# Eight-core streaming encoder: first loads in one GpSimd queue, and places of their own for the pool states, the mask and the v rows

## The diff under test

GpSimd's queue takes the first loads in this order: V, Z, the mask, the gating weights (`wTm`, `wTs`, before part of EC), U, x of tile 1, the rest of EC, OA, OB, x of tiles 2 and 3. It starts on `xe` instead of on x of tile 0. x of tile 0 comes in two halves with a semaphore each. z's states are copied to `acc` by ScalarE and stored from there, the mask goes to a part of `nrs`, the v rows to the buffers of the squares (`sqb`). VectorE makes the first three sums of squares (`first_sums`) in place of GpSimd. The masking of the gating weights, the v rows, and the squares of tile 1 come later in the program order; in layer 2 the norms of tiles 3 and 4 move by one tile.

```diff
+    gmask = nrs[:].bitcast(BF16)[:, 1024:1280]
...
+    half = {(0, "xe", 0): 0, (0, "mix", 0): 1, (0, "mix", 1): 0}
+    def sums_of(l, which, j):
+        return DSUM if (l, which, j) in ((0, "xe", 0), (0, "mix", 0), (0, "mix", 1)) else PAD
+    def ZST(g):
+        return acc[:, g * 60:(g + 1) * 60]
 
     def x_event(l, which, k, j):
...
+        if l % 2 == 0:
+            return j + 2 if j in (1, 2) else None
...
-            w.wait_ge(PAD, (l, which, j, KC - 1))
+            w.wait_ge(sums_of(l, which, j), (l, which, j, KC - 1))
...
-            if j == 0:
-                norm(l, "mix", mix_norm_of(l, 0))
+            if late:
+                norm(l, "mix", 1)
...
+                slab_wait((l, "EC"))
...
+                if (l, which, j) == (0, "mix", 0) and k >= 4:
+                    ready = [(XIN0B, 0)]
+                square((l, which, j, k), (sums_of(l, which, j), (l, which, j, max(k, 1))), xs(k, c0, n), n, ready)
...
+            if l % 2 == 0 and which == "ffn" and j == 0:
+                w.wait_ge(DMX, (l, "wmask", 1))
...
-                if j > 0 and nxt is not None:
+                if j > 0 and nxt is not None and (l, nxt) != (2, 3):
+                    if gi == 0:
+                        w.wait_ge(OV, (l, 1))
...
-                if j == 0 and g >= 2:
-                    w.wait_ge(ZO[g - 2], (l, 0))
-                if j == 1:
-                    w.wait_ge(ZO[g + 2 if g < 2 else g], (l, 0))
...
+                w.wait_ge(*((DSUM, (0, "mix", 0, KC - 1)) if l == 0 else (PAD, (l, "mix", 3, KC - 1))))
+                act.activation(out=segs(ZST(g), 4), in_=segs(PS(b, TS, c0=HALO - Z0[l]), 4)[:, :, 49:64],
+                               func=AF.Copy).then_inc(*AEV.inc((l, "zst", g)))
                 act.activation(out=segs(ZEXT(q, 0, 316), 4)[:, :, 15:79], in_=segs(PS(b, TS, c0=HALO - Z0[l]), 4),
                                func=AF.Copy).then_inc(*AEV.inc((l, "z", j, g)))
...
-            if late:
-                squares(l, "mix", 1, range(KC))
...
-                        w.wait_ge(OV, (l, c - 1 - (ng - 2)))
+                        w.wait_ge(DMX, (l, "vf", j, c - 1))
...
-            if j == 0:
-                rstd(l, "mix", nxt)
+            if late:
+                w.wait_ge(OV, (l, 1))
+                squares(l, "mix", 1, range(KC))
+                rstd(l, "mix", 1)
...
+        def first_sums(which, j, before):
+            n = norm_span(0, which, j)[1]
+            hf = half[(0, which, j)]
+            for k in range(1, KC):
+                w.wait_ge(SQ, (0, which, j, k))
+                if k > 1:
+                    w.wait_ge(DSUM, (0, which, j, k - 1))
+                elif before is not None:
+                    w.wait_ge(DSUM, (*before, KC - 1))
+                if j == 1 and k == 1:
+                    w.wait_ge(ZO, (0, 0))
+                if j == 1 and k == KC - 1:
+                    w.wait_ge(GRP, (0, "xe", "sq", 0))
+                dve.tensor_tensor(out=ACB(hf, n) if k == KC - 1 else acc[:, 0:n], in0=SQB(0, n) if k == 1 else acc[:, 0:n],
+                                  in1=SQB(k % 2, n), op=ALU.add).then_inc(*DSUM.inc((0, which, j, k)))
...
-                if g >= 2:
-                    w.wait_ge(ZO[g - 2], (l, 0))
-                elif l > 0:
+                if l > 0 and g < 2:
...
-                    w.wait_ge(DMX, (l, "wmask", 1))
...
+            def mask_weights():
+                w.wait_ge(GM, l)
+                for v in range(2):
+                    wv = WMT(l, v, 0, 1024).rearrange("p (h i) -> p h i", h=8)
+                    mk = gmask[:, v * 128:(v + 1) * 128].unsqueeze(1).broadcast_to([P, 8, 128])
+                    dve.tensor_tensor(out=wv, in0=wv, in1=mk, op=ALU.mult).then_inc(*DMX.inc((l, "wmask", v)))
+            def v_row(q):
+                v = SQB(q, 512)
+                w.wait_ge(LNT, l)
+                w.wait_ge(DMX, (l, "vf", j, ng - 2 + q))
+                dve.tensor_tensor(out=v, in0=v, in1=MXF(0), op=ALU.mult).then_inc(*DMX.inc((l, "vg", q)))
+                w.wait_ge(DMX, (l, "vg", q))
+                dve.tensor_tensor(out=v, in0=v, in1=MXF(1), op=ALU.add).then_inc(*DMX.inc((l, "vrow", q)))
 
...
+                    w.wait_ge(*((DSUM, (0, "mix", 0, KC - 1)) if l == 0 else (PAD, (l, "mix", 3, KC - 1))))
+                    dve.tensor_scalar(out=SQB(gi - (ng - 2), 512), in0=BUF(gi), scalar1=mu, scalar2=rs, op0=ALU.subtract,
                                       op1=ALU.mult).then_inc(*DMX.inc((l, "vf", j, gi)))
...
+                if j == 0 and g == 1:
+                    mask_weights()
+            if j == 0:
+                v_row(0)
+                v_row(1)
...
-            if j == 0:
-                norm(l, "mix", mix_norm_of(l, 0))
+            if late:
+                first_sums("mix", 1, (0, "mix", 0))
...
-                    w.wait_ge(OV, (l, 1))
+                    w.wait_ge(DMX, (l, "vf", j, ng - 1))
...
+                if late and c == 1:
+                    norm(l, "mix", 1)
...
+        first_sums("xe", 0, None)
+        first_sums("mix", 0, (0, "xe", 0))
...
-                pool.dma_start(out=ring[:, b:b + 1024], in_=wTm_d[:, i * 1024:(i + 1) * 1024]).then_inc(*SLAB[s].inc(name))
-                pool.dma_start(out=ring[:, b + 1024:b + 2048], in_=wTs_d[:, i * 1024:(i + 1) * 1024]).then_inc(*SLAB[s].inc(name))
+                if l > 0:
+                    gating_weights(l)
...
+        def gating_weights(l):
+            i, b = l // 2, slot_base((l, "EC"))
+            pool.dma_start(out=ring[:, b:b + 1024], in_=wTm_d[:, i * 1024:(i + 1) * 1024]).then_inc(*GM.inc(l))
+            pool.dma_start(out=ring[:, b + 1024:b + 2048], in_=wTs_d[:, i * 1024:(i + 1) * 1024]).then_inc(*GM.inc(l))
...
+        def load_x(j):
+            c0, n = span(j, 0)
+            src = xin.rearrange("p (k t) -> p k t", k=KC)[:, :, c0:c0 + n]
+            dst = x_sb[:].rearrange("p (k t) -> p k t", k=KC)[:, :, c0:c0 + n]
+            pool.dma_start(out=dst, in_=src).then_inc(*XIN[j].inc(j))
...
+            if (l, which, j) == (2, "mix", 4):
+                w.wait_ge(ZO, (2, 0))
...
-                w.wait_ge(GRP, (l - 1, "W2", "mm", NT - 1, KC - 1))
-            pool.dma_start(out=MX(4, 256), in_=gmask_d).then_inc(*GM.inc(l))
+                w.wait_ge(HUP, (l - 1, "ffn", NT - 1, KC - 1))
+            pool.dma_start(out=gmask, in_=gmask_d).then_inc(*GM.inc(l))
...
-        w.wait_ge(XIN[0], 0)
+        w.wait_ge(XEIN, 0)
+        load()
         load()
         gmask_load(0)
-        for _ in range(5):
-            load()
-        norm(0, "xe", 0)
-        norm(0, "mix", 0)
+        gating_weights(0)
+        load()
+        load_x(1)
+        load()
+        load()
+        load()
+        load_x(2)
+        load_x(3)
...
+            sp.dma_start(out=dst[:, 0:4], in_=src[:, 0:4]).then_inc(*XIN[0].inc(0))
+            sp.dma_start(out=dst[:, 4:8], in_=src[:, 4:8]).then_inc(*XIN0B.inc(0))
...
-        def even(l):
+        def even_rows(l):
             i = l // 2
-            if l > 0:
-                even_tables(l)
             dstv = o_v.rearrange("p (g i f) -> p g i f", g=2, i=2)
-            ng = len(vgroups(l, 0))
+            for g in range(4):
+                w.wait_ge(AEV, (l, "zst", g))
+                sp.dma_start(out=out_rows(o_pool, i, 0, 4)[:, :, g, :], in_=segs(ZST(g), 4)).then_inc(*ZO.inc((l, 0)))
             for gi in range(2):
                 w.wait_ge(DMX, (l, "vrow", gi))
-                sp.dma_start(out=dstv[:, gi, i, :], in_=BUF(ng - 2 + gi)).then_inc(*OV.inc((l, gi)))
-            for g in range(4):
-                w.wait_ge(AEV, (l, "z", 0, g))
-                sp.dma_start(out=out_rows(o_pool, i, 0, 4)[:, :, g, :],
-                             in_=segs(ZEXT(g % 2, 0, 316), 4)[:, :, 64:79]).then_inc(*ZO[g].inc((l, 0)))
+                sp.dma_start(out=dstv[:, gi, i, :], in_=SQB(gi, 512)).then_inc(*OV.inc((l, gi)))
+        def even_end(l):
             w.wait_ge(DMX, (l, "zsave", NT - 1, 3))
-            sp.dma_start(out=out_rows(o_pool, i, 4, 5)[:, 0], in_=hz[:, 0:60].rearrange("p (g r) -> p g r", g=4)).then_inc(*ZO[0].inc((l, 1)))
...
+        w.wait_ge(SLAB[slot_of[(0, "V")]], (0, "V"))
         even_tables(0)
-        w.wait_ge(SLAB[slot_of[(0, "Z")]], (0, "Z"))
-        load_x(1)
-        w.wait_ge(SLAB[slot_of[(0, "EC")]], (0, "EC"))
-        load_x(2)
-        w.wait_ge(SLAB[slot_of[(0, "OB")]], (0, "OB"))
-        load_x(3)
+        even_rows(0)
+        w.wait_ge(XIN[2], 2)
         w.wait_ge(HUP, (0, "xe", 0, KC - 1))
         w.wait_ge(SQ, (0, "xe", 0, KC - 1))
         load_x(4)
-        for l in range(nlayers):
+        even_end(0)
+        for l in range(1, nlayers):
             if l % 2 == 0:
-                even(l)
+                even_tables(l)
+                even_rows(l)
+                even_end(l)
             else:
                 odd(l)
...
```

(69 more changed lines are left out.)

## The program it belongs to

```python
z = h @ w_in                                   # h = rms_norm(x, g); columns U | V | Z
a = gelu(z[..., :2 * A_WIDTH])
u = a[..., :A_WIDTH]
v = layer_norm(a[..., A_WIDTH:], a_ln_g, a_ln_b)            # rows of v are an output (new_a_v_s)
mixed = einsum("hij,nbjhc->nbihc", a_w_s * mask, v_blocks) + a_b_s
ya = u * mixed
xb_ext = concat([hist_pool, z[..., 2 * A_WIDTH:]])          # last 15 rows are an output (new_pool)
pooled = trailing means of xb_ext over 2, 4, 8, 16 rows, minus xb_ext itself
yb = (pooled @ b_pool_w) * b_scale
y = concat([ya, yb]) @ w_out;  x = x + y
x = x + square(relu(rms_norm(x) @ w_ff1)) @ w_ff2
```

## Where the time went without the edit

| | before |
|---|---|
| time, median of 3 runs (us) | 3255.47 (3252.76 to 3257.55) |
| profiled execution: its own time / span of the slowest core (us) | 3248.55 / 3247.0 |
| spans of the eight cores (us) | 3235.4 to 3247.0 |
| busy: PE, DVE, ACT, POOL (share of the span) | 93%, 50%, 30%, 19% |
| GpSimd queue (q0) / SyncE queue (q1), MB | 96.85 / 51.32 |

### Its profile

The page is one execution under the profiler, slowest core; times in us unless marked ns, Lnnn a source line. Parts: engine busy times, 40 slices in busy tenths (PEclk is TensorE's granted clock), DMA queues, the critical chain, the costliest instruction groups (busy, mean ns, idle before and its releaser), DMA issues.

```text
span 3247.0 us, 46415 instructions; the slowest of 8 cores (3235.4 to 3247.0 us)
## 1 busy us (share of the span) xinstructions
PE 3012.2 (93%) x15834; PEld 1437.9 (44%) x15834; DVE 1616.8 (50%) x2752; ACT 967.1 (30%) x1636; POOL 622.9 (19%) x555
## 2 busy tenths in 40 slices
PE   2688999999889999999997999999988899999996
PEld 1233444444434444444443444554543445455453
DVE  2676543334445674433457655333453568433345
ACT  1344211113354331111234431111235434211123
POOL 2353200002322230000142340000132214000013
PEclk8799999999999999999998999999998999999998
DMA  8103130320524031130330051130243403113012
GB/s 189 39 1 53 27 52 1 52 40 13 93 87 90 14 53 27 27 52 1 52 56 14 1 79 27 27 53 8 46 68 107 96 14 53 27 27 53 14 26 104
DMA packets 115250, 151.14 MB, mean 47 GB/s; under 512 B 21328, under 2 KB 79568, under 8 KB 114768
## 3 DMA queue, kind: packets, MB, share of 16 engines
q0 software_dynamic: 76864, 96.85, 19.1%
q1 hardware_dynamic: 38160, 51.32, 5.1%
HBM read 227.20 MB, written 17.02 MB: 75 GB/s over the span
## 4 chain that ended last, share of the span: by engine, by line
PE 79%; DMA 5%; DVE 5%; POOL 4%; issue 3%; ACT 2%; another core or an unknown queue 1%; SPq 0%; DVEq 0%; POOLq 0%; ACTq 0%
PE ps L626 31%; PE ps L642 31%; PE ps L454 9%; PE ps L534 3%; POOL acc L1459 2%; PE ps L522 2%; PE ps L545 1%; DVE h_sb L995 1%; PE ps L465 1%; DMA ws<-cscr 1%; DMA ring<-btab 1%; DMA cscr<-ws 1%; DMA ring<-w_ff 1%; POOL ws L1506 1%
## 5 line engine op out<-in xcount | busy, mean ns | idle before, releaser
L626 PE MATMUL ps<-h_sb,ring 128*128 128x512 bf16 (+4 forms) x5120 | 1047.6, 365 | 6.3 <-DVE x_sb L1003 2.9
L642 PE MATMUL ps<-ws,ring 128*128 128x512 bf16 (+4 forms) x5120 | 1043.0, 364 | 0.0
L1003 DVE TENSOR_TENSOR x_sb<-ps,x_sb 128x512 f32<-128x512 f32 (+4 forms) x880 | 518.6, 647 | 724.1 <-PE ps L642 687.4
L933 ACT ACTIVATE ws<-ps 128x512 f32<-128x512 f32 (+4 forms) x640 | 362.2, 568 | 1391.7 <-PE ps L626 1286.1
L626 PEld LDWEIGHTS ps<-h_sb,ring 128*128 128x128 bf16 x5120 | 502.5, 98 | 538.4 <-issue 11.0
L642 PEld LDWEIGHTS ps<-ws,ring 128*128 128x128 bf16 x5120 | 500.6, 98 | 529.9
L1370 DVE TENSOR_TENSOR ws<-ws 128x512 bf16<-128x512 f32 (+4 forms) x640 | 409.1, 654 | 447.9 <-ACT ws L933 446.9
L454 PE MATMUL ps<-h_sb,ring 128*128 128x512 bf16 (+6 forms) x2240 | 484.7, 375 | 73.2 <-ACT ws L753 42.8
L454 PEld LDWEIGHTS ps<-h_sb,ring 128*128 128x128 bf16 x2240 | 221.1, 100 | 326.5 <-issue 110.8
L1439 POOL DMA_DIRECT2D ring<-w_ff x64 | 52.7, 825 | 1434.7 <-PE ps L626 1197.5
L1459 POOL TENSOR_TENSOR acc<-acc,sqb 128x512 f32<-128x512 f32 (+6 forms) x240 | 291.7, 1215 | 90.8 <-ACT sqb L681 64.1
(11 more groups left out here) (116 smaller groups left out, 1185.9 us busy)
## 6 DMA issues: line engine op xcount, KB each, us to landing
ring<-w_ff POOLq DMA_DIRECT2D x64, 1024.0 KB, 9.7
ws<-cscr SPq DMA_DIRECT2D x40, 543.0 KB, 4.5
ring<-w_in_odd POOLq DMA_DIRECT2D x10, 1024.0 KB, 13.3
x_sb<-xin SPq DMA_DIRECT2D x4, 2048.0 KB, 18.9
yT<-ws SPq DMA_DIRECT2D x32, 256.0 KB, 2.1
ring<-w_in_even POOLq DMA_DIRECT2D x6, 1024.0 KB, 12.4
cscr<-ws SPq DMA_DIRECT2D x40, 136.0 KB
ring<-w_out_even POOLq DMA_DIRECT2D x4, 1024.0 KB, 27.8
```

What stands on the lines that cost most here:

```text
L626: ins = pe.matmul(PS(b, n), lhsT=RA(s, k, c % 4), rhs=hs(k, c0, n), start=(k == 0), stop=(k == KC - 1))
L642: ins = pe.matmul(PS(bs[o - o0], n), lhsT=RB(s, k % 4, o), rhs=ACTB(k, n), start=(k == 0), stop=(k == KC - 1))
L933: act.activation(out=RT(q, n), in_=PS(bank[(l, "1", p, j, c)], n), func=AF.Relu).then_inc(*AEV.inc((l, "relu", p, j, c)))
L1003: dve.tensor_tensor(out=xs(o, c0, n), in0=PS(bank[(l, *name, "mm", j, o)], n), in1=xs(o, c0, n), op=ALU.add).then_inc(*XUP.inc((l, *name, ...
```

## A guess before measuring

The prediction took TensorE to bound the kernel nearly everywhere (busy 93% of the span), except in the first 120 us and at layer 2's head. It summed 6 + 35 - 11 + 5 = 35 us: 3220 us from 3255.5, range 3204 to 3238.

## Timing with the edit

The edit saved 0.54% of the run time.

| | before | after |
|---|---|---|
| ratio of the time to before | 1 | 0.9946 (95% interval 0.993 to 0.9962) |
| profiled execution: its own time / span of the slowest core (us) | 3248.55 / 3247.0 | 3238.18 / 3236.6 |
| first V product of tile 1 in layer 0, mean of eight cores (us) | 110.9 | 98.3 |
| first product of layer 0's MLP, mean (us) | 299.3 | 284.0 |
| layer 2, first V product to first product of its MLP, mean (us) | 198.1 | 198.7 |

Some executions of either kernel had one die at a lower clock; the ratio leaves those out, and from 3254 us before it makes about 3236.5 us, 17.6 us less. The slowest core is core 3 in the profile of before and core 5 in that of after, so stages are compared by the mean of the eight cores, read from each core's timeline.

A forecast was written before the change was run, and what follows sets the result against it.

The forecast's parts named there:

- the stall of 35.12 us at the z buffers: Layer 0, tile 0, ahead of the last Z or U products: with z's states stored from their own place, 35 us go.
- the start comes earlier: Head of layer 0: VectorE makes the first sums and V weights are asked for before x lands; first matmul 6 us earlier.
- 11 us for the new wait for the v store: Layer 0, tile 1: its squares wait until the v rows are stored; charged 11 us by an 11.52 us store beside loads.
- 5 us in layer 2: Head of layer 2: the same z buffer wait goes, 7.7 us, less new waits on v store and mask; counted as 5.
- x of tile 1 does not decide: Layer 0: x of tile 1, fifth in the load queue, should land near 55 us and not decide.
- The feared way to slower: Layer 0: GpSimd's queue holds its tile 0 window sums until about 95 us; time about 3265 us; chance of slower 0.04.

## Afterwards

### Why the prediction was right in direction and twice too large

The prediction said 35 us less than 3255.5; the time fell by 17.6 us (ratio 0.9946, 0.993 to 0.9962), at the slow end of the range. At the first product of layer 0's MLP the account comes out: 41.2 us would be gained at the head if no store were waited for, the waits for stores take 25.9 of them back, and 15.3 are left; layer 2 adds nothing.

- **Right: the stall of 35.12 us at the z buffers goes, and the start comes earlier.** Before, the second pair of z groups waited until the states of the first pair were stored, and those stores waited behind loads in SyncE's program. After, TensorE runs through Z and U without that wait and is done at 50.7 us. With every store wait of tile 0 taken out of the changed kernel, the MLP of layer 0 started 41.2 us earlier than before (258.1 against 299.3), as much as the prediction's 6 us for an earlier start and 35 for the stall together. That the two add up so well is partly luck: TensorE's first work on tile 0, the sum of its squares, came 16.7 us earlier, not 6 (21.0 us against 37.7, mean of the cores), and even without store waits TensorE still stood for 14.75 us ahead of the sum of squares of tile 1.
- **Wrong in size, and the main cause of the missing half: 11 us for the new wait for the v store.** The change puts the v rows in the buffers of the squares, so the squares of tile 1 wait for that store. The 11.52 us came from a store of before issued at 82 us, when of the loads only x of tile 3 was still on its way. In the changed kernel the store is issued at 57.9 us, behind four stores of z's states and before the last 6 MB of loads in the other queue have landed, and takes 26.37 us, while TensorE stands for 40.94 us. Moving the v rows and z's states to places that nobody waits for brought the MLP of layer 0 from 284.0 to 258.1 us: the store waits cost 25.9 us, not 11.
- **The store is slow only beside the loads, but the loads alone do not make it 26 us.** With OA, OB (the weights of the output projection) and x of tiles 2 and 3 issued only after the v rows were stored, and nothing else changed, the store took 2.17 us, tile 1 started at 71.6 us instead of 98.3, and the ratio to before was 0.9887 (0.9858 to 0.9917). In the kernel before with the new order of the loads alone, the v rows are stored ahead of z's states and took 7.8 to 9.1 us beside the same loads; in the changed kernel, which stores z's states first, they took 23.6 to 28.1. So the price of 11 us would have covered the loads; what the prediction left out is that the change also puts four stores ahead, which themselves took 16.6 to 33.8 us. That these hold the v rows up is the reading left, not shown by a run of its own. The Trainium skill, page "Trainium Kernel Development and Optimization", section Key Constraints, says that transfers issued from different engines' queues run on the same 16 DMA engines and interleave; by that rule a queue of its own does not protect a store, and the trace agrees: 7.8 to 9.1 us beside the loads, with z's states behind it, against 2.0 to 3.6 with those loads held. The Trainium skill, page "DMA: Bandwidth & Descriptors", section Queues, rings and completion order, adds that an engine takes the queues in turn, packet by packet; no run here shows the turns themselves.
- **Not seen: a second store behind the first.** With the wait for the v store alone taken away, tile 1 only moved from 98.3 to 89.5 us: z's states had moved into the buffer that the sums of tile 1 write, and a store of 30 KB from there took 31.31 us. The prediction listed this place as a gain only.
- **Wrong: 5 us in layer 2.** Its mixer took 198.1 us before and 198.7 after. The wait of 7.6 us for the z buffers is gone, but others grew. Waits of TensorE in layer 2 on the slowest core, before and then after (us in total, times, longest):

```profile
PE ps L454 <- ACT ws L753: 7.6, 1, 7.6
PE ps L454 <- DVE x_sb L1003: 2.8, 1, 2.8
PE ps L510 <- DVE ring L1149: 2.4, 2, 2.0
```

```profile
PE ps L468 <- DVE x_sb L1041: 9.7, 2, 5.6
PE ps L525 <- DVE ring L1189: 5.3, 2, 5.0
```

  The new waits are for VectorE: for x at the head of the Z products and for the tables of the gating. The change moved norms and the v rows within the layer, which may have brought them; no run tried these moves one by one.
- **Right: x of tile 1 does not decide.** It landed after 40.7 us from its issue at 12.7, at 53.4 us, close to the 55 forecast, and the chain of waits never passes through it.
- **The feared way to slower did not come.** GpSimd issued all its loads by 17.9 us and made its first window sums at 37.96 us; its queue did not hold it.
- **Which part earned the gain.** Before, with z's states alone in a place of their own and all loads as they were, the MLP of layer 0 started at 282.1 us; with the new order of loads alone at 287.3; with the whole change at 284.0 (before 299.3). Either part by itself makes most of the gain or all of it, and in each case the next small store beside the loads ends it.

### What to carry to other kernels

When a wait for a store is taken away, look for the next reader of a buffer that a store still holds: a place of its own helps only if nothing soon writes there. Price a store by the loads that stand beside it at its new time and by the stores ahead of it in its own queue, not by a row from another moment, and either keep it off the path or issue the loads that are not yet needed behind it.

### What the runs showed that was not expected

A store of 30 KB took 31.31 us from its issue, and one of 256 KB 26.37 us, while a queue of loads on another engine was full; without those loads the second took 2.17 us, and beside such loads, but with the smaller stores behind it instead of ahead, 7.8 to 9.1 us. Holding 6 MB of loads back for that store gave much more than it cost: with them held the MLP of layer 0 started at 263.0 us, 21.0 us earlier than with them in the queue from the start.
